# Neighbourhood attention: probabilities normalised on GpSimd ahead of their turn, one step later, with the turn ahead of the scores

### What is the reference?

```python
# neighbourhood_mixer, for the latent tokens (16 heads of 64, window 8 x 16 of a 16 x 64 grid, and 256 context keys)
s_loc = q_r . k_win * scale + bias          # over the window
s_ctx = q_r . k_c * scale                   # over the context
p = softmax(concat(s_loc, s_ctx))
o = p_loc . v_win + p_ctx . v_c
y = (o * silu(g)) @ w_out
x = x + gate * y
out = rms_norm(x, final_g)
```

### What was edited?

GpSimd multiplies each step's probabilities by the inverse sums, and turn waits for that. The lag from scores to turn goes from 2 steps to 3, and in TensorE's loop turn now stands ahead of scores; VectorE's loop keeps its order. The turned inverse sums, their copy on ScalarE and their product with the gate are left out. The first waits for counters of transfers are skipped at the start of the stage (and one in grouped attention). The last tile of the output has its own residual buffer, in the place of two probability buffers, loaded ahead, and its store is split in two. Cut to its core:

```diff
-        LAG = 2
+        normed = c.sem("n_normed")
+        x_last, st_last = c.sem("x1_last_in"), [c.sem(f"x_last_stored{b}") for b in range(2)]
+        LAG = 3
         PV = LAG + 3
         OUT = PV + 1
...
             def _(pe):
                 def scores(p):
                     s, i, a, f, slot = place(p)
-                    if p % 4 == 0:
+                    if p % 4 == 0 and p:
                         pe.wait_ge(qkl[slot], 16 * (p // 8 + 1))
...
                     if k == 0:
-                        pe.wait_ge(expd, p + 1)
+                        pe.wait_ge(normed, p + 1)
                     if p:
                         pe.wait_ge(lod, 2 * (p - 1) + k + 1)
...
                     if not second:
-                        pe.wait_ge(recd, 2 * gr + 2)
                         if gr >= 2:
                             pe.wait_ge(sumd, gr - 1)
-                            pe.wait_ge(invd, gr - 1)
-                        for r in range(2):
-                            at = (2 * gr + r) % 8
-                            pe.transpose(O[:, gr % 2, 256 + r * P:256 + (r + 1) * P],
-                                         rec[:, at:at + 1].broadcast_to([P, P]), consts["ident"][:, :])
...
                 for p in range(END):
                     q = p - LAG
-                    if p < STEPS:
-                        scores(p)
                     if 0 <= q < STEPS:
                         turn(q, 0)
                         turn(q, 1)
+                    if p < STEPS:
+                        scores(p)
                     gr = (p - PV + 1) // 2
...
                     if gr >= 2:
                         act.wait_ge(od, gr - 1)
-                    act.copy(inv[rows(a), :], O[rows(a), gr % 2, 256:512]).then_inc(invd, 1)
                     act.copy(half[rows(a), :], O[rows(1 - a), gr % 2, 0:256]).then_inc(halfd, 1)
...
                 def x_in(tile):
-                    act.dma_start(x[:, :], tile_rows(io["x1"], tile)).then_inc(xl, 16)
+                    if tile == TILES - 1:
+                        act.wait_ge(td, 2 * STEPS)
+                    act.dma_start(x_of(tile), tile_rows(io["x1"], tile)).then_inc(xl if tile < TILES - 1 else x_last, 16)
...
-                        dve.wait_ge(bl[gr % SETS], 16 * (gr // SETS + 1))
+                        if gr:
+                            dve.wait_ge(bl[gr % SETS], 16 * (gr // SETS + 1))
...
+                def normalise(p):
+                    pool.wait_ge(recd, p + 1)
+                    pr = prob[:, p % 3, :]
+                    pool.tensor_scalar(pr, pr, rec[:, p % 8:p % 8 + 1], None, ALU.mult).then_inc(normed, 1)
+
+                def gate(gr):
                     s, i, a, _, slot = place(2 * gr)
-                    pool.wait_ge(invd, gr + 1)
                     if a == 0:
                         pool.wait_ge(vl[slot], 96 * (gr // 4 + 1))
-                    if gr >= 2:
-                        pool.wait_ge(od, gr - 1)
-                    pool.tensor_tensor(inv[rows(a), :], inv[rows(a), :], g[rows(a), gr // 2 % 3, :], ALU.mult).then_inc(gid, 1)
-                    pool.wait_ge(gid, gr + 1)
                     pool.wait_ge(sumd, gr + 1)
+                    pool.wait_ge(normed, min(2 * gr + OUT, STEPS))
                     if a == 0 and gr >= 2:
                         pool.wait_ge(old, gr // 2)
-                    pool.tensor_tensor(o[rows(a), :], half[rows(a), :], inv[rows(a), :], ALU.mult).then_inc(od, 1)
+                    pool.tensor_tensor(o[rows(a), :], half[rows(a), :], g[rows(a), gr // 2 % 3, :], ALU.mult).then_inc(od, 1)
...
+                for p in range(END):
+                    if 0 <= p - 2 < STEPS:
+                        normalise(p - 2)
+                    if p > OUT and (p - OUT) % 2 == 1 and (p - OUT) // 2 < STEPS // 2:
+                        gate((p - OUT) // 2)
```

More of the change, by code:

```diff
@@ L930, in scores @@
                     a, n = key_chunks(p)[k]
-                    if k == 0 and p in (0, 4, 8):
+                    if k == 0 and p in (0, 4, 8) and not (p == 0 and isinstance(h, int) and h == 0):
                         at_least(pe, q_lo, 3, h, (0, 4, 8).index(p))
@@ L1813, in o_step, with x_of @@
             return n // 16, (n // 8) % 2, n % 8
+        def x_of(tile):
+            return x[:, :] if tile < TILES - 1 else prob[:, 0:2, :].rearrange("p a n -> p (a n)")[:, 0:D]
         def tile_rows(ap, tile):
@@ L1844, in vg_in @@
                     if u >= 3:
-                        sp.wait_ge(gid, 2 * (u - 3) + 2)
+                        sp.wait_ge(od, 2 * (u - 3) + 2)
                     sp.dma_start(g[:, u % 3, :], io["gl"][i, :, s * 256:s * 256 + 256]).then_inc(vl[slot], 16)
@@ L1968, in norm @@
                         act.wait_ge(st, 16 * tile)
-                    act.activation(work[:, :], x[:, :], ACT.Square, accum_out=ss[:, tile:tile + 1]).then_inc(sqd, 1)
+                    act.activation(work[:, :], x_of(tile), ACT.Square, accum_out=ss[:, tile:tile + 1]).then_inc(sqd, 1)
                     act.wait_ge(sqd, tile + 1)
@@ L1974, in x_in @@
                 def x_in(tile):
-                    act.dma_start(x[:, :], tile_rows(io["x1"], tile)).then_inc(xl, 16)
+                    if tile == TILES - 1:
+                        act.wait_ge(td, 2 * STEPS)
+                    act.dma_start(x_of(tile), tile_rows(io["x1"], tile)).then_inc(xl if tile < TILES - 1 else x_last, 16)
                 def x_out(tile):
-                    act.wait_ge(outd, tile + 1)
-                    act.dma_start(tile_rows(io["out"][0], tile), work[:, :]).then_inc(st, 16)
+                    if tile < TILES - 1:
+                        act.wait_ge(outd, 2 * tile + 2)
+                        act.dma_start(tile_rows(io["out"][0], tile), work[:, :]).then_inc(st, 16)
+                        return
+                    for b in range(2):
+                        act.wait_ge(outd, 2 * tile + b + 1)
+                        act.dma_start(tile_rows(io["out"][0], tile)[:, :, 512 * b:512 * b + 512],
+                                      work[:, 512 * b:512 * b + 512]).then_inc(st_last[b], 16)
                 for p in range(END):
@@ L1997, in _ @@
                         x_out(done[0])
-                        if done[0] + 1 < TILES:
+                        if done[0] + 1 < TILES - 1:
                             x_in(done[0] + 1)
-                act.wait_ge(st, 16 * TILES)
+                    if p == STEPS + 4:
+                        x_in(TILES - 1)
+                act.wait_ge(st, 16 * (TILES - 1))
+                for b in range(2):
+                    act.wait_ge(st_last[b], 16)
             @block.vector
@@ L2037, in residual @@
                     cols = slice(512 * b, 512 * b + 512)
-                    dve.wait_ge(xl, 16 * (tile + 1))
-                    dve.tensor_tensor(x[:, cols], acc[:, b, :], x[:, cols], ALU.add).then_inc(x2d, 1)
+                    if tile < TILES - 1:
+                        dve.wait_ge(xl, 16 * (tile + 1))
+                    else:
+                        dve.wait_ge(x_last, 16)
+                    to = x_of(tile)[:, cols]
+                    dve.tensor_tensor(to, acc[:, b, :], to, ALU.add).then_inc(x2d, 1)
                 def finish(tile):
@@ L2044, in finish @@
                     dve.wait_ge(rcd, tile + 1)
-                    dve.scalar_tensor_tensor(out=work[:, :], in0=x[:, :], scalar=rinv[:, tile:tile + 1], in1=gain[:, :],
-                                             op0=ALU.mult, op1=ALU.mult).then_inc(outd, 1)
+                    for b in range(2):
+                        cols = slice(512 * b, 512 * b + 512)
+                        dve.scalar_tensor_tensor(out=work[:, cols], in0=x_of(tile)[:, cols], scalar=rinv[:, tile:tile + 1],
+                                                 in1=gain[:, cols], op0=ALU.mult, op1=ALU.mult).then_inc(outd, 1)
                 for p in range(END):
@@ L2071, in _ @@
                     pool.memset(bias[i][:, :, 0:NCTX], 0.0).then_inc(zero, 1)
-                for gr in range(STEPS // 2):
+                def normalise(p):
[3 more added lines that the diff above has]
+                def gate(gr):
                     s, i, a, _, slot = place(2 * gr)
-                    pool.wait_ge(invd, gr + 1)
                     if a == 0:
                         pool.wait_ge(vl[slot], 96 * (gr // 4 + 1))
-                    if gr >= 2:
-                        pool.wait_ge(od, gr - 1)
-                    pool.tensor_tensor(inv[rows(a), :], inv[rows(a), :], g[rows(a), gr // 2 % 3, :], ALU.mult).then_inc(gid, 1)
-                    pool.wait_ge(gid, gr + 1)
                     pool.wait_ge(sumd, gr + 1)
+                    pool.wait_ge(normed, min(2 * gr + OUT, STEPS))
                     if a == 0 and gr >= 2:
                         pool.wait_ge(old, gr // 2)
-                    pool.tensor_tensor(o[rows(a), :], half[rows(a), :], inv[rows(a), :], ALU.mult).then_inc(od, 1)
```

(3 more changed lines are left out.)

### What did one profiled run look like?

The page is one execution under the profiler, slowest core; times in us unless marked ns, Lnnn a source line. Parts: engine busy times, 40 slices in busy tenths (PEclk is TensorE's granted clock), DMA queues, the critical chain, the costliest instruction groups (busy, mean ns, idle before and its releaser), DMA issues. The chain is left out here.

```text
span 1641.3 us, 25853 instructions
## 1 busy us (share of the span) xinstructions
PE 1567.2 (95%) x9704; PEld 1350.9 (82%) x9704; DVE 796.6 (49%) x1872; ACT 784.7 (48%) x1804; POOL 308.5 (19%) x330
## 2 busy tenths in 40 slices
PE   6899999997999999989999999999998999999997
PEld 3677778896999999978887788889997888888886
DVE  4522212216888888853431221232213877776773
ACT  5321121226777777745542221122113887767772
POOL 1111201001222111100120000000920443333331
PEclk8999999999999999999999999999998999999999
DMA  9455502308111253042226565657647998998872
GB/s 362 139 176 174 177 26 83 116 33 257 23 23 23 95 167 97 17 129 81 67 78 211 179 180 154 216 167 234 194 125 253 308 312 258 262 258 249 258 220 64
DMA packets 201935, 264.52 MB, mean 161 GB/s; under 512 B 33378, under 2 KB 166068, under 8 KB 197684
## 3 DMA queue, kind: packets, MB, share of 16 engines
q1 hardware_dynamic: 199508, 254.49, 51.2%
q10 hardware_dynamic: 2304, 8.39, 2.0%
HBM read 193.62 MB, written 85.05 MB: 170 GB/s over the span
## 5 line engine op out<-in xcount | busy, mean ns | idle before, releaser
L1472 PE MATMUL p<-h_hi,w_hi 128*128 128x512 f32 (+1 forms) x448 | 168.2, 375 | 5.6 <-ACT g_stage L1587 3.7
L1473 PE MATMUL p<-h_lo,w_hi 128*128 128x512 f32 (+1 forms) x448 | 167.7, 374 | 0.0
L1474 PE MATMUL p<-h_hi,w_lo 128*128 128x512 f32 (+1 forms) x448 | 167.6, 374 | 0.0
L1065 ACT ACTIVATE prob<-S,nm,qk_inv 128x512 f32<-128x512 f32 (+1 forms) x208 | 146.3, 707 | 11.3 <-DVE nm L1001 11.3
L494 PE MATMUL pp<-h_hi,w_hi 128*128 128x512 f32 (+1 forms) x408 | 147.9, 363 | 0.1
L496 PE MATMUL pp<-h_hi,w_lo 128*128 128x512 f32 (+1 forms) x408 | 144.6, 354 | 0.0
L495 PE MATMUL pp<-h_lo,w_hi 128*128 128x512 f32 (+1 forms) x408 | 144.4, 354 | 0.0
L2014 DVE CUSTOM_DVE_ANT_0 nprob<-nS,bias_set 128x640 f32<-128x640 f32 x128 | 105.3, 822 | 78.3 <-PE nS L1873 57.5
L1954 ACT CAST npt_hi<-nTB 128x256 fp32r<-128x256 f32 (+1 forms) x256 | 102.3, 425 | 65.0 <-PE nTB L1884 62.4
L1077 ACT CAST pthi<-TB 128x512 fp32r<-128x512 f32 (+1 forms) x192 | 99.3, 517 | 63.0 <-PE TB L946 62.3
L1019 DVE TENSOR_TENSOR ptlo<-TB,pthi 128x512 fp32r<-128x512 f32 (+1 forms) x192 | 114.5, 596 | 29.8 <-ACT pthi L1077 28.0
(11 more groups left out here) (239 smaller groups left out, 4187.1 us busy)
## 6 DMA issues: line engine op xcount, KB each, us to landing
kq_scratch<-p_stage SPq DMA_DIRECT2D x128, 256.0 KB, 4.2
keys<-kq_scratch SPq DMA_DIRECT2D x32, 1024.0 KB, 5.5
bias_set<-bias_scratch SPq DMA_DIRECT2D x64, 384.0 KB, 7.1
wside<-in_mod_w SPq DMA_DIRECT2D x17, 1024.0 KB, 5.1
v_strip<-v_scratch SPq DMA_DIRECT2D x128, 128.0 KB, 5.8
bias_scratch<-bias_wide_scratch SPq DMA_DIRECT2D x16, 768.0 KB, 11.0
w_raw<-in_na_w_in SPq DMA_DIRECT2D x11, 1024.0 KB, 7.4
w_raw<-in_ga_w_in SPq DMA_DIRECT2D x9, 1024.0 KB, 5.5
```

What stands on the lines that cost most here:

```text
L1065: act.activation(prob[:, p % 5, a:a + n], S[:, score_bank(p, k), 0:n], ACT.Exp, bias=nm[:, p % 5:p % 5 + 1], scale=q_scale(h - 1, p) if p ...
L1472: pe.matmul(ps[:, bank, 0:width], whi[:, k, ws], hi[:, k, a:a + width], start=(k == 0), stop=False)
L1473: pe.matmul(ps[:, bank, 0:width], whi[:, k, ws], lo[:, k, a:a + width], start=False, stop=False)
L1474: last = pe.matmul(ps[:, bank, 0:width], wlo[:, k, ws], hi[:, k, a:a + width], start=False, stop=(k == KT - 1))
```

### How fast was the old version?

| what | us |
|---|---|
| median of 3 runs (1641.72 to 1649.27) | 1647.68 |
| the profiled execution's own time | 1643.23 |
| span of the profiled execution | 1641.3 |
| TensorE matmul busy | 1567.2 (95%) |
| VectorE busy | 796.6 (49%) |
| ScalarE busy | 784.7 (48%) |
| GpSimd busy | 308.5 (19%) |
| mean granted TensorE clock | 0.988 of full speed |

### What was predicted before the run?

The prediction took a ring through scores, biggest, low and the next turn to bound each step at 3.29 us. Its sum was 1647.7 + 70 (ring) + 8 (tile ends) - 5 (counter and end) = 1721 us; forecast 1720, range 1690 to 1765.

### Did it help?

New time over old: 1.0426, so slower.

| what | before | after |
|---|---|---|
| median, us (4 runs before, 4 after) | 1645.09 | 1716.96 |
| the profiled execution's own time, us | 1643.23 | 1717.64 |
| span of the profiled execution, us | 1641.3 | 1715.9 |
| mean granted TensorE clock | 0.988 | 0.980 |

The ratio after to before is 1.0426, with a 95% interval of 1.0401 to 1.045: slower by 72 us in the medians.

A forecast was written before the change was run, and what follows sets the result against it.

The forecast's parts named there:

- The ring: Neighbourhood stage: turn(q+1) waits for low(q), low for biggest(p), biggest for scores(p), scores(p+1) for turn(q+1); no step shorter, 70 us more.
- The kernel before: Neighbourhood stage before the change: TensorE sets the pace almost alone, VectorE finds next scores ready after low; 2.74 us a step.
- The length of the ring: One step's chain through VectorE and TensorE: 1.98, 0.05, 0.31 and 0.95 us, together 3.29, 0.55 more than before.
- The ends of the tiles: At tile ends, ScalarE's norm holds up the halves that low waits for; some 8 us more.
- the clock: TensorE, idle in each step, may be granted less clock, lengthening each scores and turn; no size given.
- GpSimd keeps up: GpSimd's added normalisation per step was expected to keep up, since turn has a whole step more; no cost given.
- The counter at the start: Ahead of the stage's first scores: the 4.36 us for which TensorE waited for the counter go.
- about 1 us at the end: At the end of the kernel: about 1 us was to go.
- The rest of the work that the change removes: Two turned inverses per pair on TensorE and one copy per pair on ScalarE: removed work lies beside the ring.
- The strongest way to the other side: VectorE's and TensorE's parts overlap, TensorE's own work stays the limit: near 1625 us; chance of faster by over 0.5%: 0.07.

### Why the forecast held, and which of its terms did not

The forecast was 1720 us, slower, within 1690 to 1765; measured were 1716.96 against 1645.09, slower by 4.26% (interval 4.01 to 4.50). Its main mechanism is shown. All five terms of its sum were off and nearly cancelled, so that the number came within 3 us is in part luck. In what follows scores and turn are pieces of a step on TensorE, biggest and low on VectorE, exps and high on ScalarE; the mean step is the mean distance from one biggest to the next over the 128 steps, and the undisturbed step the median over four steps in a row, which leaves out the ends of the tiles.

**The ring.** The forecast said that by moving the turn ahead of the scores on TensorE, while on VectorE low still stands behind biggest, scores, biggest, low, the next turn and the next scores become one chain, and that no step can be shorter than it. This is the main cause: this order alone (with the lag of 3), put into the kernel before, took 1714.70 us, and with low ahead of biggest and high ahead of exps in addition 1645.02 us against 1645.34 for the kernel before. The turn stands ahead of the scores and the lag is 3 in both. The steps say the same: the first 36, without the output projection on TensorE, took 2.24 us each before and 3.29 after, the other 91 2.93 and 3.39. TensorE's work no longer sets them.

**The kernel before.** The forecast also said that VectorE finds the next scores ready when it leaves low. The waits before show biggest waiting for the scores in 59 of 128 steps, 57.5 us in all. The sum did not use this reading. It spread its loss evenly over the steps, where nearly half of it (37.7 of 80.3 us) fell in the first 36.

**The length of the ring.** It was put at 3.29 us, 0.55 more than the mean step before, worth 70 us. Undisturbed it is 3.18 us, with the order alone as well as in the changed kernel with a shortened normalisation: 127 x (3.18 - 2.73) = 57 us. What was too large is VectorE's part, put at 1.98 us from one step with unite less half of the 0.46 us that unite takes. In the four steps of the changed kernel from 1500.68 on it is 1.96, 1.63, 2.22 and 1.64 us, 1.86 on average. In the steps without unite low starts while the accumulator of biggest is still being read (both at 1504.66); why one step with unite takes 1.96 and the next 2.22 stays open.

**The ends of the tiles.** Put at 8 us on top of the ring. In the run with the order alone the mean step is 3.285 us where the undisturbed one is 3.18: 127 x 0.10 = 13 us. Part of the mechanism is the one forecast: ScalarE's norm with its two table loads delays high, and low waits for it. The timeline of the changed kernel at one of five such places:

```profile
1424.05 1.28 ACT L1945 ACT_TABLE_LOAD   x1
...
1425.34 0.83 ACT L1945 ACTIVATE nprob<-nprob,selector 128x640 f32<-128x640 f32 x1
...
1426.17 0.73 ACT L1954 CAST npt_hi<-nTB 128x256 fp32r<-128x256 f32 x2
...
1426.55 0.94 DVE L2039 TENSOR_TENSOR npt_lo<-nTB,npt_hi 128x256 fp32r<-128x256 f32 x2 [1.24 <-ACT npt_hi L1954]
...
1427.09 0.20 PEld L1890 LDWEIGHTS nTB<-ident,nprob 128*128 128x128 f32 x2 [2.21 <-issue]
```

The other part is the clock, which the forecast named and gave no term. The windows after at this place (length us, busy us of PE, PEld, DVE, ACT and POOL, then granted clock, DMA share, GB/s):

```profile
1425.00:1427.00 2.00, 0.32 (x2) 0.00 (x0) 0.76 (x3) 1.99 (x6) 1.45 (x3) 1.00 0.06 22
1428.00:1431.00 3.00, 3.00 (x13) 2.81 (x13) 2.91 (x6) 0.97 (x3) 2.08 (x1) 0.50 0.45 44
```

TensorE was idle from 1425.3 to 1427.1, and then the granted clock was 0.50, the lower of its two levels (1.2 GHz), for some 3 us; the other four ends of tiles show it too, and so does the run with the order alone. From the first weight load of the scores (1427.98) to biggest (1429.62) it took 1.64 us here, where it is 0.95 at the full clock. By an estimate from these two distances the clock is 5 x 0.69, between 3 and 4, of the 13 us. The kernel before also has TensorE idle at its tile end, from 1386.6 to 1388.0, and its granted clock was 1.00 there.

**GpSimd keeps up.** This step failed. The forecast gave the normalisation no price, since the turn has a whole step more. It takes 1.91 us, and together with the gate and the splitting it makes GpSimd's work for two steps about 2 x 1.91 + 0.73 + 0.57 = 5.1 us. That is less than two steps of the ring, but it comes in an order: every fourth step two normalisations stand behind the gate and the splitting, and the turn waits for the first of them. The timeline of the changed kernel:

```profile
1509.58 0.74 POOL L2113 TENSOR_TENSOR on_lo<-n_o,on_hi 128x256 fp32r<-128x256 f32 x1
...
1510.31 3.78 POOL L2093 TENSOR_SCALAR nprob<-nprob,selector 128x640 f32<-128x640 f32 x2
...
1511.16 0.89 DVE L2039 TENSOR_TENSOR npt_lo<-nTB,npt_hi 128x256 fp32r<-128x256 f32 x2
...
1512.24 0.53 PEld L1890 LDWEIGHTS nTB<-ident,nprob 128*128 128x128 f32 x5 [0.85 <-POOL nprob L2093]
```

Low had ended at 1512.05 and its first half earlier; the turn waited until 1512.24 for GpSimd, and all five transposes followed from there. This fourth step took 3.37 us; with the order alone, and nothing normalised on GpSimd, every fourth step took 3.01, and the other three were as long as here. In all steps this is 10 us, taken as the 80.3 us by which the change lengthens the 127 steps less the 70.2 us by which the order alone does; with the normalisation cut to 64 of 640 columns the kernel took 1702.61 us instead of 1716.96, in one run. Beside the ring it is small; without the ring it decides. With low ahead of biggest and high ahead of exps the changed kernel still took 1719.51 us, and only with the shortened normalisation in addition 1641.02, in one run.

**The counter at the start.** This step failed too: 4.36 us of waiting ahead of the first scores, which the profile put down to a counter, were to go. The skipped wait left them: TensorE waits 4.37 us at the same place, now put down to TensorE's own queue, and ScalarE waits 3.9 us there before and after. So the counter was not what held TensorE; what did stays open. Instead 6.4 us were gained where nothing had been forecast, at the start of grouped attention, where the change skips a wait as well. The timelines of before and of after:

```profile
378.77 0.80 PE L936 MATMUL S<-k_hi,qhi 128*128 128x512 f32 x1 [7.63 <-POOLq L1141]
```

```profile
372.02 0.47 PE L936 MATMUL S<-k_hi,qhi 128*128 128x512 f32 x1 [1.19 <-PEq L124]
```

No run undid this wait alone. That it is the cause is read from the traces: the idle time here is 1.19 us in all five kernels with the skip and 7.63 or 7.64 in all three without it.

**The sum.** Forecast were 70 + 8 - 5 us, the 5 being the counter and about 1 us at the end. By the traces it is 57 for the ring, 13 for the ends of the tiles, 10 for GpSimd, -6.6 for the earlier start and 1 more at the end, where 1 less was forecast: 74 us. The rest of the work that the change removes, 128 transposes on TensorE and 64 copies on ScalarE, lay beside the ring, as forecast: the undisturbed step is 3.18 us with it (the order alone) and without it (the shortened normalisation).

**The strongest way to the other side** was that TensorE's own work stays the limit, with about 1625 us. It would have needed the engines to run beside one another; the windows, with the columns as above, show TensorE idle instead; the first line is before, the others are after:

```profile
1300.00:1340.00 40.00, 39.43 (x287) 35.18 (x287) 33.78 (x99) 35.29 (x89) 17.75 (x27) 1.00 1.02 313
```

```profile
1300.00:1340.00 40.00, 27.49 (x186) 22.73 (x185) 23.60 (x67) 23.28 (x54) 30.78 (x25) 1.00 0.70 216
1500.00:1550.00 50.00, 44.43 (x265) 34.73 (x263) 31.34 (x86) 31.98 (x72) 36.66 (x29) 0.97 0.70 219
```

The fear that idle time within each step would lower the clock was not borne out: with TensorE busy for 27.49 of 40 us the granted clock was 1.00. It was lower only in short stretches, at the ends of the tiles as above and at the start of the stage, where it was 0.50 from 1250 to 1265 us after, and before from 1255 to 1260.

### What carries over to other kernels?

Before two pieces of one engine's loop change places, write down for each engine in which order it does its pieces, and follow the waits across the engines until they come back to where they began: if the way round one step holds the work of two engines one after the other, that sum is the step, however idle each engine is. Such a ring can be opened on either engine. Here putting low ahead of biggest, with high ahead of exps, gave back all that putting turn ahead of scores had cost (1714.70 to 1645.02 us); putting the scores back ahead of the turn in the changed kernel gave back 43 us. When one ring is opened, look for the next one right beneath it, and run the two cuts together as well as apart, or a true cause looks false: alone, low ahead of biggest left the changed kernel at 1719.51 us, with the shortened normalisation it took 1641.02.

### What did the runs show of the hardware?

GpSimd's multiplication with one value for each partition is no faster than its operations on two tensors. It took 1907 ns for 640 columns and 466 for 64, so (1907 - 466) / 576 = 2.50 ns for each further column. Operations on two tensors took 2404 ns for 1024 columns and 742 for 256, 2.16 ns a column, and copies with a change of type 1039 and 397 ns, 0.84 ns a column. The Trainium skill, GPSIMD Engine Reference, section 3.1, states 1.03 cycles for each element for a short body, limited by the port, and section 1 a clock of 1.2 GHz. The copies agree with that (0.84 ns is 1.0 cycle); the multiplication differs (2.50 ns is 3.0 cycles), and the measurement decides.

GpSimd and VectorE slowed one another down at the ends of the tiles. At each of the five the normalisation took 2.42 us instead of 1.89, and the two halves of finish, VectorE's last step of the norm, 1.87 us beside it, where the last two took 1.42 us with GpSimd at rest (timeline after, one of the five and the last):

```profile
1427.66 1.87 DVE L2063 SCALAR_TENSOR_TENSOR x_work<-x_strip,selector,final_gain 128x512 f32<-128x512 f32 x2
1427.66 2.42 POOL L2093 TENSOR_SCALAR nprob<-nprob,selector 128x640 f32<-128x640 f32 x1 [0.26 <-DVE selector L2032]
```

```profile
1711.10 1.42 DVE L2063 SCALAR_TENSOR_TENSOR x_work<-nprob,selector,final_gain 128x512 f32<-128x512 f32 x2
```

The Trainium skill, GPSIMD Engine Reference, section 1, states that the two engines share their ways into SBUF and contend when VectorE reads two inputs from there. By that rule, the trace agrees: finish reads two tensors from SBUF, and both were longer together.
